# Three FFN down projections in Strassen's form over pairs of output blocks, on eight NeuronCores

## The chip, the cores and the metric

The kernel runs on the 8 cores of one Trainium2 chip. Each core works on 2048 of the 16,384 positions by itself; nothing is exchanged. The metric is the device time of the slowest core in microseconds (us), the median of the runs.

## What is computed

One layer on x of shape (2, 8192, 1024), fp32:

```
x = x + 0.5 * SwiGLU_1(rmsnorm(x))          # 1024 -> 2816 -> 1024: silu(h Wg) * (h Wu) @ Wd
h = rmsnorm(x); u = h @ W_in                # pool channels, q, k, v, 512 columns each
yA = pool_mixer(u_pool) @ w_branch_pool     # trailing means over 2, 4, 8, 16
yB = chunk_attention(q, k, v) @ w_branch_attn   # chunks of 64, 8 chunks back
x = x + (sigmoid(gateA) * yA + sigmoid(gateB) * yB) @ W_out
x = x + 0.5 * SwiGLU_2(rmsnorm(x))
out = rmsnorm(x)
```

## The kernel before

The features lie on the 128 partitions in 8 chunks of 128, the positions in the free dimension. A half ("sub", s = 0 or 1) is 512 positions; `xs` holds two halves of x in fp32, `hs` their normed bf16 chunks. The work is five FFN passes p and two mixer windows, in the order p = 0 (halo and second half, FFN 1), 1 (one half, FFN 1), window A, 2 (FFN 2), 3 (FFN 1 of the next 1024 positions), window B, 4 (FFN 2). Passes 0, 2, 3 and 4 have two halves.

The order on every engine is written out by hand: each of `tensor_engine`, `scalar_engine`, `vector_engine`, `gpsimd_engine` and `sync_engine` has its own loops, and they wait on each other through counted semaphores (`Count`: `did` numbers a step of work, `at` gives the number to wait for). `Turns` deals out buffers and PSUM banks 0 to 4 in turn (`BANK`), and the taker waits for what empties it. Banks 5 to 7 hold norm sums.

**The up projection** (`up`, lines 820, 1253, 1616) makes 22 tiles a(j, s) of 128 x 512 bf16 for each half, in `areg`. In passes 2 to 4 (`PAIRED`, line 197) it already has Strassen's form in nine of eleven weight loads: `paired` (lines 738, 1219, 1576) makes 14 products of 4 matmuls; GpSimd makes the sums of weight blocks (`block_sums`, line 532, four operations of 1024 elements), VectorE the sums of the inputs (`half_sums`, line 1561, into `th`, that is `Vt`).

**The down projection** (`down`, lines 869, 1276, 1655) is plain: for each of 8 output blocks m and each half one group of 22 matmuls of 512 columns (`down_group`, line 853), one weight load DNm of 2816 columns for both halves. VectorE adds half of the bank to x (`evict`, line 1637); ScalarE squares the new x (`square_summed`, line 1158), VectorE adds the squares of chunks 1 to 6 (`add`, line 1479) into one of the buffers of `ftmp`, and PE sums them over the partitions with a matrix of ones (`sum_rest`, line 656; `ones`, line 637); ScalarE makes Ln and Exp of it (`scale`, line 1171), VectorE applies it (`apply`, line 1455). The norms have names: GFA0 is the final norm of window A's half 0, G2B1 the mixer norm of window B's half 1, G1B0 and G1B1 are the first norms of the next 1024 positions, made ahead from `xp`, which the SP queue loads into the upper part of `areg`. The last pass takes its blocks 5 to 7 of half 1 in six quarter groups of 256 columns (`last_down`, line 877), so that less is left to do after the last matmul.

Side work is interleaved by ticks: `step(side)` runs one portion of a generator, and `later(n, work)` (line 1880) starts one after n ticks.

**Weights** go through the ring, five places of 4096 bf16 columns. `SLOT_LIST` is the order of all loads, `ring_places` (line 268) says where each goes and which earlier one must have been read. GpSimd issues them (`load`, line 523) and makes the sums between two loads (`stream`, line 548):

```
while True:
    k = load()
    if is_summed(k - 1) and is_summed(k - 2):
        block_sums(k - 1)
```

Of the kernel before, what the change touches and what calls it, by code (L numbers as in the profile page):

```python
# [217 lines left out]

def down_order(p):
# [14 lines left out]
def _def_list():  # L234
# [3 lines left out]
    def down(p):  # L238
        SLOT_LIST.extend((p, f"DN{PASS_F[p]}_{m}") for m in range(8))
# [16 lines left out]
RAW_SLOTS, SUM_SLOTS = (0, 1, 2), (3, 4)  # L256
# [5 lines left out]

def is_summed(k):
    ph, name = SLOT_LIST[k]
    return ph in PAIRED and name[:2] == "GU" and int(name.split("_")[1]) >= NHEAD


def ring_places():

    at, nth, freed_by = {}, {}, {}  # L270
    sums_at, sums_freed_by = {}, {}
    holds = {i: -1 for i in range(RING_SLOTS)}
    loads = {i: 0 for i in range(RING_SLOTS)}
    n_sums = 0
# [34 lines left out]
def build_nc(tables):  # L309
# [11 lines left out]
    with es:  # L321
# [10 lines left out]
        ring = sb("ring", [128, RING_SLOTS, SLOT_ELEMS], BF16)  # L332
# [112 lines left out]
        s_ring = [semaphore(f"slot{i}") for i in range(RING_SLOTS)]  # L445
# [25 lines left out]
        def sync_engine(e):  # L471
# [12 lines left out]
            q.wait_ge(s_ring[4], 16)  # L484
# [34 lines left out]
        def gpsimd_engine(e):  # L519
# [3 lines left out]
            def load():  # L523
                k = next(slots)
                i = SLOT_AT[k]
                o, size = SLOT_OFF[SLOT_LIST[k][1]]
                if SLOT_FREED_BY[k] >= 0:
                    q.wait_ge(s_mm, MM.at("slot", SLOT_FREED_BY[k]))
                e.dma_start(out=ring[:, i, 0:size], in_=wst[:, o:o + size]).then_inc(s_ring[i], 16)  # L529
                return k  # L530

            def block_sums(k):

                a, s = blocks_of(k), summed_of(k)
                q.wait_ge(s_ring[SLOT_AT[k]], 16 * SLOT_NTH[k])
                q.wait_ge(s_mm, MM.at("slot", SUMS_FREED_BY[k]))
# [1413 lines left out]
```

## Time and profile before

| | us |
|---|---|
| median of 3 runs (1449.81 to 1551.88) | 1449.89 |
| the profiled execution | 1449.45 |
| its span, slowest core (the cores: 1445.1 to 1447.5) | 1447.5 |
| PE busy | 1427.6 |
| DVE busy | 715.0 |
| ACT busy | 543.6 |
| POOL busy | 333.0 |

The span is what the profile covers; the profiled execution is 2 us longer. PE is TensorE, DVE VectorE, ACT ScalarE, POOL GpSimd, SP the queue that loads and stores x. L860 is line 860 of the kernel before. In a row of the timeline the first number is the start in us from the span's begin, the second how long the group lasts; the duration of one matmul in it overlaps the next.

### The profile page before, as it was taken

Reading aid. Unit: us, or ns where it says so; the run is one execution under the profiler, and the core shown is the slowest. Engines: PE = TensorE matmul, PEld = TensorE weight load, DVE = VectorE, ACT = ScalarE, POOL = GpSimd, SP = SyncE. Lnnn points to the kernel's source line nnn. Section 1 sums busy time; section 2 is a strip of 40 time slices with the busy share of each in tenths; the row PEclk is TensorE's granted clock in tenths of the full one; section 3 lists DMA queues with packets and bytes.
Section 4 is the critical chain, followed back from the end, with each engine's and each line's share of the span. In section 5 each row is a group of like instructions: output and inputs, shape, how many; then the busy total and the mean of one; then the engine's idle time right before and its main releaser. Section 6 shows DMA issues by size and latency. Waiting matters only on the chain.

```text
span 1447.5 us, 21202 instructions; the slowest of 8 cores (1445.1 to 1447.5 us)
## 1 busy us (share of the span) xinstructions
PE 1427.6 (99%) x7526; PEld 662.7 (46%) x7526; DVE 715.0 (49%) x1123; ACT 543.6 (38%) x845; POOL 333.0 (23%) x277
## 2 busy tenths in 40 slices
PE   8999999999999999999999999999999999999997
PEld 5444444444444444444444444444444444444445
DVE  2435545212346665565545565523637655555425
ACT  4213112311346743345513344411357534344312
POOL 3000000000000002477500268500000005477200
PEclk9999999999999999999999999999999999999999
DMA  9963345998841163354472894553440335344623
GB/s 198 185 132 56 61 78 89 188 175 143 134 88 30 18 118 71 84 91 88 79 161 40 215 188 90 89 101 66 85 86 2 59 47 100 59 88 91 108 51 117
DMA packets 32038, 142.93 MB, mean 99 GB/s; under 512 B 2880, under 2 KB 5312, under 8 KB 21568
## 3 DMA queue, kind: packets, MB, share of 16 engines
q0 software_dynamic: 19728, 119.28, 47.1%
q1 hardware_dynamic: 12208, 22.28, 4.7%
q8 instruction: 64, 1.05, 0.3%
q14 instruction: 38, 0.31, 0.1%
HBM read 248.25 MB, written 8.39 MB: 177 GB/s over the span
## 4 chain that ended last, share of the span: by engine, by line
PE 96%; DVE 1%; ACT 1%; DMA 1%; issue 1%; POOL 0%; DVEq 0%; ACTq 0%; POOLq 0%
PE ps L747 22%; PE ps L860 22%; PE ps L844 21%; PE ps L631 12%; PE ps L962 8%; PE ps L1025 4%; PE ps L1008 3%; PE ps L984 2%; PE ps L638 1%; DMA xs<-xT 1%; PE ps L907 1%; PE ps L721 0%; PE ps L923 0%; PE ps L697 0%; DVE areg L1459 0%
## 5 line engine op out<-in xcount | busy, mean ns | idle before, releaser
L860 PE MATMUL ps<-areg,ring 128*128 128x512 bf16 x1518 | 330.2, 379 | 0.0
L844 PE MATMUL ps<-hs,ring 128*128 128x512 bf16 x1376 | 298.7, 379 | 0.0
L529 POOL DMA_DIRECT2D ring<-wst x122 | 65.6, 540 | 992.4 <-PE ps L860 274.0
L860 PEld LDWEIGHTS ps<-areg,ring 128*128 128x128 bf16 x1518 | 148.6, 98 | 178.0
L747 PE MATMUL ps<-hs,ring 128*128 128x512 bf16 x864 | 209.5, 379 | 0.5 <-ACT ring L1228 0.4
L844 PEld LDWEIGHTS ps<-hs,ring 128*128 128x128 bf16 x1376 | 134.6, 98 | 162.2 <-issue 0.7
L747 PE MATMUL ps<-Vt,ring 128*128 128x512 bf16 x648 | 161.9, 379 | 0.8 <-DVE ftmp L1587 0.5
L1156 ACT ACTIVATE sqt<-xs 128x512 bf16<-128x512 f32 x89 | 56.0, 629 | 258.2 <-DVE xs L1652 174.1
L747 PEld LDWEIGHTS ps<-hs,ring 128*128 128x128 bf16 x864 | 84.4, 98 | 102.9 <-issue 1.6
L631 PE MATMUL ps<-areg,ring 128*128 128x512 bf16 (+1 forms) x544 | 117.0, 367 | 0.0
L747 PEld LDWEIGHTS ps<-Vt,ring 128*128 128x128 bf16 x648 | 63.3, 98 | 77.7 <-issue 1.7
L1652 DVE SCALAR_TENSOR_TENSOR xs<-ps,xs 128x512 f32<-128x512 f32 x53 | 36.6, 691 | 122.3 <-PE ps L860 122.2
L1228 ACT ACTIVATE ftmp<-ps 128x512 f32<-128x512 f32 x104 | 62.0, 597 | 75.0 <-PE ps L747 75.0
L1629 DVE TENSOR_TENSOR areg<-ftmp,ps 128x512 bf16<-128x512 f32 x46 | 31.4, 687 | 106.5 <-PE ps L844 82.8
L962 PE MATMUL ps<-hs,ring 128*128 128x512 bf16 x384 | 83.9, 379 | 0.0
L631 PEld LDWEIGHTS ps<-areg,ring 128*128 128x128 bf16 x544 | 50.9, 98 | 60.8 <-issue 1.0
L1766 DVE TENSOR_TENSOR ps<-ps,biasT 128x512 f32<-128x512 f32 (+1 forms) x80 | 43.7, 582 | 54.5 <-PE ps L984 54.5
L1270 ACT ACTIVATE ftmp<-ftmp 128x512 f32<-128x512 f32 x44 | 27.6, 629 | 101.9 <-DVE ftmp L1539 101.9
L1270 ACT ACTIVATE ftmp<-ps 128x512 f32<-128x512 f32 x46 | 27.5, 597 | 99.9 <-PE ps L844 99.8
L537 POOL TENSOR_TENSOR ring<-ring 128x1024 bf16<-128x1024 bf16 x27 | 57.8, 2141 | 30.0 <-DMA ring<-wst 29.6
L1025 PE MATMUL ps<-hs,ring 128*64 128x512 bf16 x512 | 64.4, 384 | 0.0
L631 PE MATMUL ps<-hs,ring 128*128 128x512 bf16 x256 | 60.5, 379 | 0.0
(139 smaller groups left out, 1597.5 us busy)
## 6 DMA issues: line engine op xcount, KB each, us to landing
ring<-wst POOLq DMA_DIRECT2D x80, 1024.0 KB, 10.4
ring<-wst POOLq DMA_DIRECT2D x40, 704.0 KB, 8.2
xs<-xT SPq DMA_DIRECT2D x3, 2048.0 KB, 22.5
outT<-xs SPq DMA_DIRECT2D x12, 512.0 KB, 12.7
areg<-xT SPq DMA_DIRECT2D x3, 1536.0 KB, 16.6
xs<-xT POOLq DMA_DIRECT2D x8, 512.0 KB, 13.5
outT<-xs SPq DMA_DIRECT2D x8, 256.0 KB, 2.5
ring<-wst POOLq DMA_DIRECT2D x6, 256.0 KB, 14.4
```

The lines of the kernel that those rows point to most:

```text
L529: e.dma_start(out=ring[:, i, 0:size], in_=wst[:, o:o + size]).then_inc(s_ring[i], 16)
L537: e.tensor_tensor(out=s[:, 0], in0=a[:, 1, :, 0], in1=a[:, 1, :, 1], op=ALU.add).then_inc(s_gps, GP.did("s1", k))
L631: ins = t.matmul(out, l(kc), r(kc), start=(kc == 0), stop=(kc == n - 1))
L747: ins = t.matmul(bank_ap(bank), lhs[:, c * 128:(c + 1) * 128], rhs(c), start=start and c == 0, stop=c == 3, skip_group_check=True)
L844: ins = t.matmul(bank_ap(b), ring[:, SLOT_AT[k], base + kc * 128:base + (kc + 1) * 128], hs[:, kc, cols], start=(kc == 0), stop=(kc == 7))
L860: ins = t.matmul(bank_ap(b), ring[:, sl, j * 128:(j + 1) * 128], a_ap(j, s), start=(j == 0), stop=(j == NJ - 1))
L962: ins = t.matmul(bank_ap(b), l, r, start=(kc == 0), stop=(kc == 7))
L1025: ins = t.matmul(ps[64 * e:64 * e + 64, b * 512:(b + 1) * 512], ring[:, SLOT_AT[k], w0:w0 + 64], hs[:, kc, s * 512:(s + 1) * 512], start=( ...
L1156: e.activation(out=sqt[:, i, :], in_=src, func=AF.Square).then_inc(s_act, AC.did("sq", nid, kc))
L1228: e.activation(out=wt_ap(i), in_=bank_ap(b), func=AF.Copy).then_inc(s_act, AC.did(n, p, jp, w))
L1270: e.activation(out=ftmp[:, i, :], in_=src, func=AF.Silu).then_inc(s_act, AC.did("silu", p, j, s))
L1766: e.tensor_tensor(out=near, in0=near, in1=biasT[:, 2 * p:2 * p + 2, t0:t0 + nn], op=ALU.add).then_inc(s_dve, DV.did("bias", w, i))
```

## The change

The down projection of passes 2, 3 and 4 takes output blocks 0 to 5 in three pairs. For a pair n (blocks 2n, 2n+1), the two halves of the 22 input tiles (low j < 11, high j >= 11) and the two halves of positions, seven products of 11 matmuls (m1 to m7, Winograd's variant) take the place of eight. Blocks 6 and 7 stay whole groups. The sequence of products and groups is `down_steps`:

```diff
+def down_steps(p):
+    first = ((6, 0), (6, 1), (7, 0), (7, 1)) if p == 2 else ((6, 0), (7, 0))
+    steps = [("whole", m, s) for m, s in first]
+    steps += [("m1", 0), ("m2", 0), ("m1", 1), ("m2", 1)]
+    steps += [(x, 0) for x in ("m6", "m5", "m7", "m3", "m4")]
+    if p == 2:
+        steps += [(x, 1) for x in ("m6", "m5", "m7", "m3", "m4")]
+        steps += [(x, 2) for x in ("m1", "m2", "m6", "m5", "m7", "m4", "m3")]
+    else:
+        steps += [(x, 1) for x in ("m6", "m5", "m7")]
+        steps += [("m1", 2), ("m2", 2), ("m6", 2), ("m4", 1), ("m7", 2), ("m4", 2), ("m5", 2), ("m3", 1), ("m3", 2)]
+    if p == 3:
+        steps += [("whole", 6, 1), ("whole", 7, 1)]
+    return steps
```

Products of a pair accumulate in one bank and are read in between: m1, then m6, m7 and m4 are added to bank "a", m3 to the bank of m5. After each, VectorE adds half of the bank to the x block to which the sum goes (`gather`), and the next product into that bank waits for it. Blocks 6 and 7 of half 1 in pass 4 are four quarter groups.

VectorE makes four sets of 11 half tiles (`half_diff`), each tile one subtraction of 512 columns, into `Vt`, `Kt`, `ftmp`, `rtmp`, `Pt`, `hs` and `areg`, all of them free at that time. The four weight sums of a pair (d1 to d4) are of 1408 columns; GpSimd makes those of pairs 0 and 1 in passes 3 and 4 and of pair 1 in pass 2, VectorE the others. Before d4 of pair 0 (in pass 2 before d1 of pair 1) GpSimd waits for the last half tile:

```diff
+            def down_sums(p, n):
...
+                e.tensor_tensor(out=s1, in0=low2, in1=high2, op=ALU.add).then_inc(s_gps, GP.did("d1", p, n))
+                q.wait_ge(s_gps, GP.at("d1", p, n))
+                e.tensor_tensor(out=s2, in0=s1, in1=low1, op=ALU.subtract).then_inc(s_gps, GP.did("d2", p, n))
+                e.tensor_tensor(out=low2, in0=low1, in1=low2, op=ALU.subtract).then_inc(s_gps, GP.did("d3", p, n))
...
+            def halves_done(p):
+                q.wait_ge(s_dve, DV.at("half", p, 2 if p == 2 else 3, HALF_J - 1))
...
+                    if kind == "down" and p != 2:
+                        if n == 2:
+                            down_sums(p, 0)
+                        if n == 4:
+                            halves_done(p)
+                            last_sum(p, 0)
+                        if n == 5:
+                            down_sums(p, 1)
+                            last_sum(p, 1)
+                    if kind == "down" and p == 2 and n == 4:
+                        halves_done(p)
+                        down_sums(p, 1)
+                        last_sum(p, 1)
```

On VectorE what stands between the steps is in `between`, and the loop in `paired_down`:

```diff
+            def between(p, x):
+                if p == 2:
+                    if x == ("whole", 6, 0):
+                        half_diff(2, 3, range(6))
+                    if x == ("whole", 6, 1):
+                        half_diff(2, 3, range(6, HALF_J))
+                        weight_sum(2, 0, 3)
+                    if x == ("whole", 7, 1):
+                        half_diff(2, 2, range(HALF_J))
+                    if x == ("m2", 0):
+                        weight_sum(2, 0, 4)
+                else:
+                    if x == ("whole", 7, 0):
+                        half_diff(p, 2, range(6))
...
+                if x == (("m4", 1) if p == 2 else ("m7", 1)):
+                    for i in (1, 2, 3):
+                        weight_sum(p, 2, i)
+                if x == ("m2", 2):
+                    weight_sum(p, 2, 4)
...
+            def paired_down(p, side):
+                half_diff(p, 0, range(HALF_J))
+                half_diff(p, 1, range(HALF_J))
+                if p == 2:
+                    weight_sum(2, 0, 1)
+                    weight_sum(2, 0, 2)
```

The ring becomes one stretch of 20480 columns with a place for each load by column, and ten semaphores; blocks 6 and 7 of passes 3 and 4 are loaded into the part of `areg` that `xp` used. The sums of squares of GFA0, GFA1, G2B0, G2B1 and GFB0 are kept in a PSUM bank in place of `ftmp`. G1B1 is summed by eight matmuls with ones. Norm GFA0 is scaled and applied in pass 3's up projection, not in pass 2's down projection. The side work and the quarters:

```diff
-            down(2, ahead(), apply_pairs("GFA0", *in_place(0)))
+            paired_down(2, later(22, apply_pairs("G1B1", xp_ap, lambda kc: hs_ap(kc, 1))))
-            up(3, later(2, apply_pairs("GFA1", *in_place(1))))
-            down(3, nothing(), apply_pairs("G2B0", *into_hs(0)))
+            up(3, later(3, itertools.chain(apply_pairs("GFA0", *in_place(0)), apply_pairs("GFA1", *in_place(1)))))
+            paired_down(3, later(25, apply_pairs("G2B0", *into_hs(0))))
...
+                evict_quarter(1, 6)
+                for k0 in (0, 2, 4):
+                    apply_quarter(0, k0)
                 evict_quarter(1, 7)
```

How the instructions stand. First VectorE at the start of pass 2's down projection, before (L1597 is the last product of the up projection, L1459 norm G1B0, L1652 an eviction, L1485 an add of squares):

```order
L1597 TENSOR_TENSOR areg<-ftmp,ps 128x512
L1459 SCALAR_TENSOR_TENSOR hs<-areg,cvt,ps 128x512 x6
L1459 SCALAR_TENSOR_TENSOR hs<-Pt,cvt,ps 128x512
L1459 SCALAR_TENSOR_TENSOR hs<-ftmp,cvt,ps 128x512
L1652 SCALAR_TENSOR_TENSOR xs<-ps,xs 128x512 x3
L1485 TENSOR_TENSOR ftmp<-ftmp,sqt 128x512
```

The same place of the changed kernel, from the last two half tiles of the third set on (L1964 is `half_diff`, L1979 to L1989 are `weight_sum`, L1933 an eviction, L2022 a gather, L1766 an add; from here on the lines are those of the changed kernel). Ahead of these rows stand, behind norm G1B0, 22 half tiles, two weight sums, eviction (6, 0), 6 half tiles, eviction (6, 1) and 3 half tiles:

```order
L1964 TENSOR_TENSOR rtmp<-areg,ftmp 128x512 x2
L1985 TENSOR_TENSOR ring<-ring 128x1408
L1933 SCALAR_TENSOR_TENSOR xs<-ps,xs 128x512
L1766 TENSOR_TENSOR ps<-ps,sqt 128x512
L1933 SCALAR_TENSOR_TENSOR xs<-ps,xs 128x512
L1964 TENSOR_TENSOR areg<-areg 128x512 x11
L1766 TENSOR_TENSOR ps<-ps,sqt 128x512
L2022 SCALAR_TENSOR_TENSOR xs<-ps,xs 128x512 x2
L1989 TENSOR_TENSOR ring<-ring 128x1408
L1766 TENSOR_TENSOR ps<-ps,sqt 128x512
L2022 SCALAR_TENSOR_TENSOR xs<-ps,xs 128x512 x2
L1766 TENSOR_TENSOR ps<-ps,sqt 128x512
```

Evictions that stood one behind the other with PE's groups now have 44 half tiles and four weight sums among them; the two gathers in one row are those of m1 and m2 of pair 0, and L1989 is d4 of pair 0.

GpSimd at the end of pass 3's up projection, before (L529 is a load, L537 to L545 are `block_sums`):

```order
L529 DMA ring<-wst 128x2816
L537 TENSOR_TENSOR ring<-ring 128x1024
L540 TENSOR_TENSOR ring<-ring 128x1024
L542 TENSOR_TENSOR ring<-ring 128x2x512
L545 TENSOR_TENSOR ring<-ring 128x1024
L529 DMA ring<-wst 128x2816 x7
L529 DMA ring<-wst 128x4096 x4
```

After the block sums of the last weight load of that pass, the changed kernel has (L684 is a load, L705 the last of the block sums, L718 to L721 are `down_sums`, L728 is `last_sum`):

```order
L705 TENSOR_TENSOR ring<-ring 128x1024
L684 DMA ring<-wst 128x2816
L718 TENSOR_TENSOR ring<-ring 128x1408
L720 TENSOR_TENSOR ring<-ring 128x1408
L721 TENSOR_TENSOR ring<-ring 128x1408
L684 DMA ring<-wst 128x2816 x2
L728 TENSOR_TENSOR ring<-ring 128x1408
L684 DMA ring<-wst 128x2816
L718 TENSOR_TENSOR ring<-ring 128x1408
L720 TENSOR_TENSOR ring<-ring 128x1408
```

GpSimd only loaded during a down projection; now eight sums stand between the loads, and the load of block 5 (the single one after L728) is behind d4 of pair 0.

## Rows read from the trace of the kernel before

**Rows 1.** The page, parts 1 and 2: busy time, granted clock in 40 slices.
```profile
span 1447.5 us, 21202 instructions; the slowest of 8 cores (1445.1 to 1447.5 us)
...
PE 1427.6 (99%) x7526; PEld 662.7 (46%) x7526; DVE 715.0 (49%) x1123; ACT 543.6 (38%) x845; POOL 333.0 (23%) x277
...
PEclk9999999999999999999999999999999999999999
```
**Rows 2.** The page, part 4: the chain that ended last, by engine.
```profile
PE 96%; DVE 1%; ACT 1%; DMA 1%; issue 1%; POOL 0%; DVEq 0%; ACTq 0%; POOLq 0%
```
**Rows 3.** Waits of PE: us in total, times, longest.
```profile
PE ps L984 <- ACT Pt L1380: 3.2, 2, 1.6
...
PE ps L747 <- DVE ftmp L1587: 0.5, 1, 0.5
PE ps L747 <- ACT ring L1228: 0.4, 1, 0.4
PE ps L747 <- DVE ring L1587: 0.3, 1, 0.3
```
**Rows 4.** Timeline of PE, start of pass 2's down projection.
```profile
726.18 45.27 PE L860 MATMUL ps<-areg,ring 128*128 128x512 bf16 x209
771.29 0.38 PE L638 MATMUL ps<-sqt,ones_bf 128*128 128x512 bf16 x1
```
**Rows 5.** Groups by line: busy us, mean ns of one.
```profile
L1597 DVE TENSOR_TENSOR areg<-ftmp,ps 128x512 bf16<-128x512 f32 x68 | 46.8, 688 | 11.3 <-ACT ftmp L1233 3.1 <-PE ps L747 2.8 <-DVE ps L1587 0.5
L1485 DVE TENSOR_TENSOR ftmp<-ftmp,sqt 128x512 f32<-128x512 f32 x53 | 36.3, 690 | 36.0 <-ACT sqt L1156 36.0
L1730 DVE TENSOR_TENSOR ftmp<-areg 128x1039 f32<-128x1039 f32 x8 | 9.9, 1242 | 14.7 <-ACT areg L1356 14.1
L545 POOL TENSOR_TENSOR ring<-ring 128x1024 bf16<-128x1024 bf16 x27 | 57.3, 2122 | 0.0
L568 POOL TENSOR_TENSOR areg<-areg,sqt 128x512 f32<-128x512 f32 x20 | 23.1, 1154 | 27.8 <-ACT sqt L1156 27.5 <-POOL areg L568 0.2
```
**Rows 6.** Timeline of DVE, start of pass 2's down projection.
```profile
727.26 0.69 DVE L1597 TENSOR_TENSOR areg<-ftmp,ps 128x512 bf16<-128x512 f32 x1
727.86 4.04 DVE L1459 SCALAR_TENSOR_TENSOR hs<-areg,cvt,ps 128x512 bf16<-128x512 f32 x6
731.81 0.74 DVE L1459 SCALAR_TENSOR_TENSOR hs<-Pt,cvt,ps 128x512 bf16<-128x512 f32 x1
...
733.13 0.69 DVE L1652 SCALAR_TENSOR_TENSOR xs<-ps,xs 128x512 f32<-128x512 f32 x1
735.96 0.69 DVE L1652 SCALAR_TENSOR_TENSOR xs<-ps,xs 128x512 f32<-128x512 f32 x1 [2.15 <-PE ps L860]
740.70 0.69 DVE L1652 SCALAR_TENSOR_TENSOR xs<-ps,xs 128x512 f32<-128x512 f32 x1 [4.05 <-PE ps L860]
742.22 0.69 DVE L1485 TENSOR_TENSOR ftmp<-ftmp,sqt 128x512 f32<-128x512 f32 x1 [0.82 <-ACT sqt L1156]
```
**Rows 7.** Line L1574 (half sums; ns min/median/max), and timeline at 820 us.
```profile
L1574 DVE TENSOR_TENSOR Vt<-hs,Vt x6: 1218/1218/1220, 608.0 to 1252.0; 128x2048 bf16<-128x2048 bf16 x6
L1574 DVE TENSOR_TENSOR Vt<-hs x3: 1220/1221/3089, 602.7 to 1239.7; 128x2048 bf16<-128x2048 bf16 x3
...
820.21 2.11 POOL L545 TENSOR_TENSOR ring<-ring 128x1024 bf16<-128x1024 bf16 x1
820.32 3.09 DVE L1574 TENSOR_TENSOR Vt<-hs 128x2048 bf16<-128x2048 bf16 x1
```
**Rows 8.** The page, part 6: weight loads, KB each, us from issue to landing.
```profile
ring<-wst POOLq DMA_DIRECT2D x40, 704.0 KB, 8.2
```
**Rows 9.** Timeline of PE and DVE at the end.
```profile
1431.44 0.27 PE L638 MATMUL ps<-sqt,ones_bf 128*128 128x256 bf16 x1 [0.64 <-ACT sqt L1313]
...
1436.57 2.56 PE L907 MATMUL ps<-areg,ring 128*128 128x256 bf16 x22
1438.97 0.27 PE L638 MATMUL ps<-sqt,ones_bf 128*128 128x256 bf16 x1
...
1439.25 0.42 DVE L1679 SCALAR_TENSOR_TENSOR xs<-ps,xs 128x256 f32<-128x256 f32 x1
1439.59 0.86 DVE L1687 SCALAR_TENSOR_TENSOR xs<-xs,cvt,ps 128x256 f32<-128x256 f32 x2
1441.70 3.22 DVE L1687 SCALAR_TENSOR_TENSOR xs<-xs,cvt,ps 128x256 f32<-128x256 f32 x8 [1.25 <-ACT ps L1306]
```

More of the change, by code:

```diff
@@ L254, with slot_kind @@
 SLOT_NO = {x: k for k, x in enumerate(SLOT_LIST)}
-RAW_SLOTS, SUM_SLOTS = (0, 1, 2), (3, 4)
+RING = RING_SLOTS * SLOT_ELEMS
+WHOLE_AT = tuple(i * SLOT_ELEMS for i in range(RING_SLOTS))
+HEAD_AT = WHOLE_AT[:2]
+SUM_AT = (14336, 17408)
+UNIT_AT = (17408, 14336, 11264, 8448, 5632, 2816, 0)
+AHEAD_AT = {"DN6": RING, "DN7": RING + DFF}
+N_RING_SEMS = 10
 def paired_jps(p):
     return range(NHEAD, NJ // 2) if p in PAIRED else range(0)
+def slot_kind(k):
+    if k < 0:
+        return None
+    ph, name = SLOT_LIST[k]
+    n = int(name.split("_")[1]) if "_" in name else -1
+    if ph in PAIRED:
+        if name[:2] == "DN":
+            return "down", n
+        return ("summed" if n >= NHEAD else "head"), n
+    return "plain", n
@@ L263, in is_summed @@
 def is_summed(k):
-    ph, name = SLOT_LIST[k]
-    return ph in PAIRED and name[:2] == "GU" and int(name.split("_")[1]) >= NHEAD
+    kind = slot_kind(k)
+    return kind is not None and kind[0] == "summed"
 def ring_places():
[L270 to L274, printed above, removed]
-    for k, (ph, name) in enumerate(SLOT_LIST):
-        if ph in PAIRED and (name[:2] == "GU" or name[-2:] == "_0"):
-            allowed = RAW_SLOTS
+    at, freed_by, sums_at, sums_freed_by = {}, {}, {}, {}
@@ L300 @@
+        if kind == "summed" and n == NJ // 2 - 1:
+            sums_at[k], sums_freed_by[k] = put((SUM_AT[n % 2],), 3072, (k, 0), ("slot", k))
+    return at, freed_by, sums_at, sums_freed_by
+SLOT_AT, SLOT_FREED_BY, SUMS_AT, SUMS_FREED_BY = ring_places()
+SLOT_SEM = {k: k % N_RING_SEMS for k in range(len(SLOT_LIST))}
+SLOT_NTH = {k: sum(x % N_RING_SEMS == k % N_RING_SEMS for x in range(2, k + 1)) for k in range(len(SLOT_LIST))}
 UNITS = [([(-1, 0, 4)], (0, 128, 128), True),
@@ L877, in last_down @@
+            def paired_down(p, side):
+                for x in down_steps(p):
+                    if x[0] == "whole":
+                        down_group(p, x[1], x[2], nothing, side)
+                    else:
+                        if x == ("m3", 2) and p == 3:
+                            sum_rest("G2B0")
+                        half_product(p, *x)
+                        step(side)
+                        BANK.next = 0
             def last_down():
-                order = down_order(4)[:13]
@@ L910, in last_down @@
                     if n == 0:
-                        sum_rest("GFB0")
+                        for m in late:
+                            quarter_sums(m)
                     else:
@@ L1441, in scalar_engine @@
             w_out("A")
[L1442 to L1445 removed]
+            up(2, scale_far("G1B0", 20, 4), {1: "G3A1"})
+            paired_down(2, scale_far("G1B1", 9, 3))
+            up(3, nothing(), {1: "GFA0", 3: "GFA1"})
+            paired_down(3, nothing())
             w_in("B")
```

483 lines of the change are left out of this document (366 added, 117 removed).

## The prediction

> **What bounds the kernel now.** I read the engines' busy time first [rows 1]. TensorE (PE) is busy 1427.6 of 1447.5 us, its granted clock stands at 9 tenths or more (the level of 2.4 GHz) in every slice, and VectorE (DVE), ScalarE (ACT) and GpSimd (POOL) are busy half the span or less. The chain that ended last is 96% PE [rows 2], and PE's waits are few: the longest of all is 1.6 us [rows 3]. So the time is the number of matmuls times their pitch, plus the end; a gain comes from fewer matmuls, and a loss from any wait put in front of PE. Now 209 matmuls of 512 columns start at 726.18 and the next instruction at 771.29 [rows 4]: 45.11 / 209 = 0.2158 us each. In the last quarters 22 matmuls of 256 columns take 1438.97 - 1436.57 = 2.40 us, 0.109 each [rows 9].
>
> **What the change removes.** In each of the last three FFN passes three pairs of output blocks take 7 x 11 matmuls in place of 8 x 11: 33 fewer. Passes 2 and 3 lose 33 of 512 columns each, 66 x 0.2158 = 14.24 us. Pass 4 has four quarter groups where it had six, so it loses 11 of 512 columns and 44 of 256: 11 x 0.2158 + 44 x 0.109 = 7.17 us. The look-ahead norm G1B1 is now summed by eight matmuls with ones where four did it: 4 x 0.2158 = 0.86 us more. Net 20.55 us off PE, all of it on the path. Nothing else on PE changes its count.
>
> **What it adds.** Per pass: 44 subtractions on DVE of 512 bf16 elements with both inputs in SBUF (half tiles), 12 weight sums of 1408 elements, on POOL or DVE, and 26 evictions and gathers where 16 evictions stood. None of these sizes is in the trace; I take them from rows [rows 5]. DVE needs 690 ns for 512 fp32 elements and 1242 for 1039, so 1.047 ns per element and 154 ns fixed; 2048 bf16 elements in 1218 ns less 154 are 0.52 ns per element. So 512 bf16 take 0.154 + 0.266 = 0.42 us, and 1408 take 0.885. Successive DVE starts come closer than durations: six of 0.74 end within 4.04 us [rows 6], a pitch 0.08 under the duration. I take 0.335 and 0.80. The ends for the small subtraction are 0.27 (no fixed part) and 0.61 (the pitch of a 512-element fp32 operation). On POOL 512 fp32 elements take 1.154 and 1024 bf16 take 2.120, so 1408 take 2.120 + 384 x 0.00189 = 2.84 us (ends 2.12 and 4.24, twice the nearest row).
>
> The Trainium skill (VectorE: DVE Perf Modes, "The DRAIN you can't avoid") says that a next DVE operation does not start until the pipe is empty; by that the pitch would be the duration, 0.42. The six operations above overlap by 0.08 each, so rows go against it; the result it would give is rival B.
>
> **Where the additions meet PE.** T is the start of a down projection. A product of 11 matmuls (half product) takes 2.37 us, a whole group 4.75. An eviction starts 0.28 after its group's last matmul (735.96 against 726.18 + 9.50), and an add that needs ACT's square starts 1.52 after the eviction's start (740.70, 742.22) [rows 6]. DVE's last work of the up projection ends such that the next starts at T + 1.68 (727.86).
>
> Pass 3 and 4: DVE subtracts 22 tiles (T+1.7 to 9.1), evicts blocks 6 and 7 (9.1, 9.8), then goes through 22 more between gathers and adds: 6, 5, 6, 5 tiles end at 12.4, 15.3, 17.9, 20.8. It gathers m6 of pair 0 at 22.9 to 23.6; PE wants that for m7 at 9.5 + 4 x 2.37 + 2 x 2.37 = 23.7. It fits, by 0.1. POOL makes pair 0's first sums before T, waits for the tiles (20.9), and then does d4 (to 23.8), issues a load (24.5), d1 and d2 of pair 1 (to 30.4). PE wants d2 at 9.5 + 9 x 2.37 = 30.8. It fits, by 0.4. The weights land in time: a 704 KB load takes 8.2 us [rows 8] and is issued at least 12 us ahead of its use. What is late is small. In pass 4 the product m1 uses the bank of block 6, free at T+9.8 where PE comes at 9.5: 0.3. In pass 3 the first group uses a bank read by the product before the last: 0.2; m6 of pair 2 waits for a gather behind three weight sums: 0.15. At the end of pass 3 the last two of the eight G2B0 norms stand behind block 7's eviction, at T' + 0.9 and + 1.55 where PE wants chunks 6 and 7 of the next stage at 1.3 and 1.5: 0.85. GFA0's in-place norms now all run in pass 3's up projection, three pairs in its first paired step, where DVE has 12 x 0.69 = 8.3 of 12.1 us: 0.35. Together 1.85 us.
>
> Pass 2: before its first eviction DVE also applies norm G1B0, to T+6.95 (733.13) [rows 6]. Then 22 tiles (14.3), two weight sums (15.9), block evictions with 11 tiles and one weight sum between them, to 21.65; eviction (7,0), an add 1.52 later, eviction (7,1) from 23.8, 11 tiles (28.1), an add, and the gather of m1 of pair 0 from 28.7 to 29.4. PE wants that at 19.0 + 4 x 2.37 = 28.5: 0.9 us of wait. Next comes a DVE weight sum at 29.9. But POOL has begun pair 1's sums at 28.2, when the tiles were done. A DVE operation with both inputs in SBUF does not run beside a POOL operation: the half sum at 820.32 took 3.09 us where the same operation takes 1.22, and POOL's had run from 820.21 to 822.32 [rows 7]. So the weight sum starts at about 31.1 and DVE reaches the gather of m6 at 35.3 to 36.0 (an add waits for a square before it), where PE, already 0.9 late, wants it at 34.15: 1.9 more. Without the lock it would be 0.7. Pass 2: 2.8 us. The bounds of this term are 0 (ACT and DVE gaps shorter than read) and 5.
>
> The Trainium skill (GPSIMD Engine Reference, "Specifications") names this contention: the SBUF interface is shared with VectorE, for DVE operations with two SBUF inputs. The row above agrees and adds that the wait is for the whole operation. By it alone the change should be worst where both engines sum at once; in passes 3 and 4 POOL waits for the tiles, and no such pair stands together.
>
> The end: before, the last eviction starts 0.28 after the last matmul (1439.25, 1438.97) and the end follows 8.25 later (span 1447.5) [rows 9]. Now six quarter norms stand right before it, behind ACT's scale of the first half, which waits for the square of quarter block (1,6). Reckoned from the first quarter: gathers and four pairs of GFB0 norms at 0.66 each hold DVE to 8.6; square, Ln and Exp to 10.5; six norms at 0.39 to 12.9. PE ends at 10.25, so the last eviction is 2.65 late instead of 0.28: 2.4 us more, less the 0.6 wait at 1431.44 that goes: 1.8.
>
> **The sum**, against the profiled execution of 1449.45 us (span 1447.5; the median of the runs is 1449.89): - 20.55 + 1.85 + 2.8 + 1.8 = - 14.1, so 1435.35; I say 1435.4. What a measurement of this kernel tells from no change is about 2%, 29 us; this is 1%.
>
> **Rivals.**
> A, everything is hidden: pass 2's waits and the end's cost nothing, as PE's few waits in the up projections suggest [rows 3]. 1449.45 - 20.55 + about 1.5 = 1430.4. Against it: the end has no slack at all, and pass 2's DVE queue is full to T+28.
> B, DVE's small subtractions come at 0.42, or weights or POOL sums slip by as much. 44 x 0.085 = 3.7 us later in each pass, and in passes 3 and 4 only 0.1 to 0.4 of it is covered: + 3.4 + 3.4 + 3.7 = 10.5, so 1446. For it: every instruction of the second 11 waits on one of the first. POOL sums at their upper end of 4.24 give much the same: three of them stand between the tiles and d2, 4.2 us in pass 3 and in pass 4, of which 0.4 is covered.
> C, slower than before: the subtractions run at one element per cycle, as fp32 ones do (690 ns, pitch 0.61) [rows 5], since some tiles lie in buffers declared fp32 and read as bf16. 44 x 0.275 = 12.1 us in each pass, not covered: 1435.4 + 36 = 1471. It decides from a pitch of about 0.45 on: 1449.45 is reached when 14 us are added over 132 subtractions, 0.11 each. Against it: bf16 half sums run at 0.52 ns per element.
> D, the change doesn't save what it says: PE at 0.2158 per matmul is at its pitch, so products of 11 with other operands cost the same; 96% of the chain is PE [rows 2]. I see nothing for it.
>
> **Chances.** Forecast (1431 to 1440): 0.58. A: 0.15. B and the like (1440 to 1449): 0.20. C and other losses: 0.06. D: 0.01. The range goes from 1429.5 to 1446. A gain of over 2% would need 29 us where only 20.55 are removed: 0.01. A loss of over 2% needs some 50 us of new waits, beyond C: 0.03.
>
> **What would show it.** In the profile after: some 121 fewer matmuls in the down projections at an unchanged pitch, and PE's waits of a few us in all, named as DVE gathers (m6, m7 of pair 0 in pass 2), one small wait for hs at the start of the input projection of window B, and 11 us instead of 8.5 from the last 256-column matmul to the end. A subtraction of 0.42 us and a POOL sum of 2.84. Wrong would be: waits of several us in passes 3 and 4, POOL named as what PE waits for, a subtraction at 0.69, or an end within 9 us.

## The result, and the profile after the change

| | before | after |
|---|---|---|
| median of the runs | 1449.81 us | 1465.20 us |
| profiled execution | 1449.45 us | 1466.76 us |
| span of its slowest core | 1447.5 us | 1464.8 us |
| spans of its 8 cores | 1445.1 to 1447.5 | 1454.4 to 1464.8 |
| mean granted clock of its cores | .997 to .998 | .989 to .995 |

The changed kernel is 1.1% slower: ratio 1.011, 95% interval 1.0091 to 1.013. It was forecast at 1435.4 us, with a range up to 1446. In some executions the cores of one die, or of both, run at a lower granted clock and take longer; the medians and ratios here and below leave these executions out. The page of the slowest core, parts 1, 2 and 4:

```profile
span 1464.8 us, 21345 instructions; the slowest of 8 cores (1454.4 to 1464.8 us)
...
PE 1416.2 (97%) x7409; PEld 652.2 (45%) x7409; DVE 792.6 (54%) x1293; ACT 545.0 (37%) x846; POOL 391.9 (27%) x297
...
PEclk9999999999999999999999999999999989999998
...
PE 89%; DVE 5%; issue 2%; DMA 1%; ACT 1%; POOL 0%; DVEq 0%; ACTq 0%; POOLq 0%
```

PE has 117 instructions fewer than in [rows 1], but its busy time fell by 11.4 us only, the clock has an 8 in two slices (that of w_out in window B, and the last) where every slice had a 9, and DVE now has 5% of the chain [rows 2]. Waits of PE after (us in total, times, longest), which answer to [rows 3]:

```profile
PE ps L834 <- DMA ring<-wst: 11.2, 1, 11.2
PE ps L1129 <- DVE xs L2022: 8.0, 5, 2.0
PE ps L1129 <- DVE xs L1933: 4.9, 2, 4.3
PE ps L841 <- ACT sqt L1596: 3.3, 1, 3.3
...
PE ps L943 <- DVE areg L1910: 1.3, 1, 1.3
```

L834 is the plain chain of eight matmuls, L1129 a half product, L2022 a gather, L1933 a block eviction. The longest wait is in no down projection. It is w_out of window B. PE there, then its windows of 10 us (the column behind POOL's is the granted clock), then POOL, after and before:

```profile
1208.20 17.09 PE L834 MATMUL ps<-areg,ring 128*128 128x512 bf16 x72 [11.17 <-DMA ring<-wst]
```
```profile
1190.00:1200.00 10.00, 7.04 (x33) 3.01 (x31) 5.58 (x9) 1.98 (x3) 2.10 (x4) 1.00 0.00 0
1200.00:1210.00 10.00, 1.80 (x5) 0.73 (x6) 0.00 (x0) 0.00 (x0) 0.54 (x2) 0.54 0.99 156
1210.00:1220.00 10.00, 10.00 (x46) 4.37 (x45) 3.46 (x5) 3.15 (x5) 3.46 (x3) 0.95 1.01 159
```
```profile
1197.75 2.84 POOL L684 DMA_DIRECT2D ring<-wst  x5 [55.71 <-PE ps L834]
```
```profile
1180.94 2.13 POOL L529 DMA_DIRECT2D ring<-wst  x4 [41.96 <-PE ps L631]
```

POOL issues loads in order. After the change it stands for 55.71 us at the load of WO0, w_out's first weights, whose place (12288) is in window B that of GB3, the last gate weights; it then issues five loads at once (WO0, WO1 and three of pass 4), and PE has wanted the first of them since 0.7 us before. Before, the queue moved on 16.8 us earlier, with WO0 the first of its four loads: WO0 then had the place of GB2, which is read before GB3, and only the load of pass 4 that took GB3's place came later. In the new ring the down blocks of 2816 elements leave IN0 and IN2, the first loads of window B, at 8448 and 12544, each across two of the old places; the later loads fall on other places than before, and GB3 and WO0 both come to 12288. The clock in the waiting window is 0.54 (between the 1.2 and the 2.4 GHz level), and the 72 matmuls behind it take 17.09 us where 72 x 0.2158 is 15.5.

The second place is the start of pass 4's down projection (T = 1375.51). POOL, DVE and PE:

```profile
1351.66 1.10 POOL L684 DMA_DIRECT2D areg<-wst  x2
1352.74 1.08 POOL L684 DMA_DIRECT2D ring<-wst  x2
...
1372.88 2.85 POOL L718 TENSOR_TENSOR ring<-ring 128x1408 bf16<-128x1408 bf16 x1 [8.17 <-DMA ring<-wst]
1375.88 2.84 POOL L720 TENSOR_TENSOR ring<-ring 128x1408 bf16<-128x1408 bf16 x1
1378.69 3.02 POOL L721 TENSOR_TENSOR ring<-ring 128x1408 bf16<-128x1408 bf16 x1
```
```profile
1377.18 7.82 DVE L1964 TENSOR_TENSOR Vt<-areg 128x512 bf16<-128x512 bf16 x11
...
1388.62 1.28 DVE L1933 SCALAR_TENSOR_TENSOR xs<-ps,xs 128x512 f32<-128x512 f32 x2
```
```profile
1375.51 9.66 PE L1054 MATMUL ps<-areg 128*128 128x512 bf16 x44
1389.44 12.56 PE L1129 MATMUL ps<-areg,ring 128*128 128x512 bf16 x44 [4.28 <-DVE xs L1933]
```
```profile
1390.00:1400.00 10.00, 10.00 (x36) 3.97 (x34) 7.44 (x20) 1.25 (x2) 0.00 (x0) 0.73 0.03 6
```

Four loads of 704 KB are issued within 2.2 us, POOL's first sum waits for one of them until 1372.88, and its three sums end at T + 6.2. DVE's first 11 half tiles run beside them and take 7.82 us. The transfers are not what slows them: from 1377.2 to 1381.7, while the sums ran, the DMA engines moved nothing and DVE worked on 3 operations, and in the 3.3 us behind, with DMA busy at 0.63 of its time, on 11. So blocks 6 and 7 are evicted 4.0 us late, PE waits for a bank, and its next 44 matmuls take 12.56 us instead of 9.66, at a granted clock of 0.73 (the window of 10 us above). In pass 3 the same tiles took 6.76 us and PE waited 0.60 and 1.76. Pass 2, waits of PE, and DVE's fourth weight sum of pair 0:

```profile
755.98 0.38 PE L1129 MATMUL ps<-Vt,ring 128*128 128x512 bf16 x1 [0.97 <-DVE xs L2022]
762.83 2.53 PE L1129 MATMUL ps<-areg,ring 128*128 128x512 bf16 x11 [1.51 <-DVE xs L2022]
789.80 0.38 PE L1129 MATMUL ps<-Vt,ring 128*128 128x512 bf16 x1 [1.77 <-DVE xs L2022]
796.74 3.63 PE L1129 MATMUL ps<-areg,ring 128*128 128x512 bf16 x11 [2.03 <-DVE xs L2022]
```
```profile
756.55 2.03 DVE L1989 TENSOR_TENSOR ring<-ring 128x1408 bf16<-128x1408 bf16 x1
```

The first two were forecast (0.9 and 1.9), and so was the weight sum held up by POOL's (2.03 us, where the next one took 0.88). The other two waits were not forecast. The end, beside [rows 9]: PE's last 256-column group, and DVE from the norms to the last:

```profile
1451.59 2.57 PE L1183 MATMUL ps<-areg 128*128 128x256 bf16 x22
1453.99 0.27 PE L841 MATMUL ps<-sqt,ones_bf 128*128 128x256 bf16 x1
```
```profile
1454.15 2.44 DVE L2083 SCALAR_TENSOR_TENSOR xs<-xs,cvt,ps 128x256 f32<-128x256 f32 x6 [1.41 <-ACT ps L1589]
1456.51 0.42 DVE L2075 SCALAR_TENSOR_TENSOR xs<-ps,xs 128x256 f32<-128x256 f32 x1
```

The last eviction starts 2.52 us after the last matmul (2.65 was forecast).

### The profile page after: what moved, and what is told of

Read it like the earlier page. It is cut to its first block, busy times and chain, and to the rows that moved or that the text cites. A ratio compares the mean times of both kernels' runs of the same rounds, so it can differ in the third digit from the quotient of the medians.

```text
span 1464.8 us, 21345 instructions; the slowest of 8 cores (1454.4 to 1464.8 us)
## 1 busy us (share of the span) xinstructions
PE 1416.2 (97%) x7409; PEld 652.2 (45%) x7409; DVE 792.6 (54%) x1293; ACT 545.0 (37%) x846; POOL 391.9 (27%) x297
## 4 chain that ended last, share of the span: by engine, by line
PE 89%; DVE 5%; issue 2%; DMA 1%; ACT 1%; POOL 0%; DVEq 0%; ACTq 0%; POOLq 0%
PE ps L943 21%; PE ps L1040 20%; PE ps L834 12%; PE ps L1054 9%; PE ps L1129 8%; PE ps L1238 7%; PE ps L1301 4%; PE ps L1284 2%; PE ps L1260 2%; PE ps L841 1%; DMA xs<-xT 1%; DMA ring<-wst 1%; DVE xs L2022 1%; PE ps L917 0%; DVE hs L1740 0%
## 5 line engine op out<-in xcount | busy, mean ns | idle before, releaser
L684 POOL DMA_DIRECT2D ring<-wst x118 | 63.7, 541 | 891.5 <-PE ps L1040 252.2
L1040 PE MATMUL ps<-hs,ring 128*128 128x512 bf16 x1376 | 299.1, 379 | 0.8 <-ACT ftmp L1547 0.8
L943 PE MATMUL ps<-hs,ring 128*128 128x512 bf16 x864 | 209.5, 379 | 2.0 <-DVE areg L1910 1.3
L1054 PE MATMUL ps<-areg,ring 128*128 128x512 bf16 x616 | 133.6, 379 | 0.0
L834 PE MATMUL ps<-areg,ring 128*128 128x512 bf16 (+1 forms) x544 | 118.6, 370 | 11.2 <-DMA ring<-wst 11.2
L1054 PEld LDWEIGHTS ps<-areg,ring 128*128 128x128 bf16 x616 | 60.3, 98 | 72.7
L1129 PE MATMUL ps<-areg,ring 128*128 128x512 bf16 x330 | 78.5, 393 | 8.4 <-DVE xs L1933 4.9
L1238 PE MATMUL ps<-hs,ring 128*128 128x512 bf16 x384 | 84.3, 379 | 1.2 <-DVE hs L1740 1.2
L834 PEld LDWEIGHTS ps<-areg,ring 128*128 128x128 bf16 x544 | 51.1, 98 | 73.3 <-issue 14.5
L2022 DVE SCALAR_TENSOR_TENSOR xs<-ps,xs 128x512 f32<-128x512 f32 x66 | 44.9, 686 | 44.0 <-PE ps L1129 43.6
```

The lines of the kernel that those rows point to most:

```text
L684: e.dma_start(out=slot_ap(k, 0, size), in_=wst[:, o:o + size]).then_inc(s_ring[i], 16)
L834: ins = t.matmul(out, l(kc), r(kc), start=(kc == 0), stop=(kc == n - 1))
L943: ins = t.matmul(bank_ap(bank), lhs[:, c * 128:(c + 1) * 128], rhs(c), start=start and c == 0, stop=c == 3, skip_group_check=True)
L1040: ins = t.matmul(bank_ap(b), slot_ap(k, base + kc * 128, base + (kc + 1) * 128), hs[:, kc, cols], start=(kc == 0), stop=(kc == 7))
L1054: ins = t.matmul(bank_ap(b), slot_ap(k, j * 128, (j + 1) * 128), a_ap(j, s), start=(j == 0), stop=(j == NJ - 1))
L1129: ins = t.matmul(bank_ap(b), w[:, i * 128:(i + 1) * 128], rows(i), start=first and i == 0, stop=i == HALF_J - 1, skip_group_check=True)
```

## The experiments

Line numbers in the rows of a variant are its own, up to 15 above those of the kernel that it is made from. "Before" in a comparison was run beside the variant and had medians of 1448.9 to 1449.8 us.

**e1: WO0 and WO1 change places in window B.**

```diff
-            places = (WHOLE_AT[3 + int(name[-1])],)
+            places = (WHOLE_AT[3 + int(name[-1])] if ph == "A" else WHOLE_AT[4 - int(name[-1])],)
```

> The changed kernel with the two places of w_out's weights in window B exchanged: WO0 at 16384, freed by GA1, WO1 at 12288, freed by GB3. Theory (the loss is the late load): the 11.2 us wait of PE at line 834 goes, and with it the slow stretch behind it, where 72 matmuls took 17.09 us instead of 15.5, so 1.6 more: 1465.2 - 12.8 = 1452.4 us, 1450 to 1455. WO1's load, issued when GB3 is free, takes some 8 to 10 us beside the 13.9 us of WO0's 64 matmuls, so no new wait over 1 us. Rival 1 (the loss is the lower granted clock, .989 to .995 against .998, and the wait only its sign): the cores stay 8 us apart and the time is above 1459. Rival 2 (any load there comes late because the memory is busy): PE waits 5 us or more for WO1 and the time is 1458 to 1462.

Measured: 1456.62 us, 8.6 less than the changed kernel; ratio to before 1.0055 (1.0043 to 1.0068). The 11.2 us wait at WO0 is gone, but the time is 4.2 us above the forecast and outside its range, since WO1, now the load behind GB3, is late too. The expectation had 64 matmuls in front of WO1; w_out goes through all eight blocks of one half first, so PE wants it after 32, 6.9 us. On four cores it came 1.5 to 1.75 us late and the span was 1443 to 1447; on the other four 3.85 to 4.1 us late and 1453 to 1455. One of each (cores 1 and 7):

```profile
1200.29 8.79 PE L834 MATMUL ps<-areg,ring 128*128 128x512 bf16 x40 [1.65 <-DMA ring<-wst]
```
```profile
1205.56 11.36 PE L834 MATMUL ps<-areg,ring 128*128 128x512 bf16 x40 [3.85 <-DMA ring<-wst]
```

So neither the theory nor a rival holds whole. Rival 2 had a part (a wait for WO1, of 4 us and not 5 or more), and of rival 1 the cores' distance came (11.7 us), but not the time. The wait of 3.85 us cost 2.57 more in the matmuls behind it, the one of 1.65 nothing. Which cores are late is no accident: in each of the pairs 0/1, 2/3, 4/5 and 6/7 it is the core whose POOL issued WO1 second, by its own clock (1192.45 on core 1 and 1198.63 on core 0, for one). The same holds for the wait at WO0 in the changed kernel (8.5 to 8.9 us on the first core of a pair, 11.0 to 11.7 on the second). What the two cores of a pair share is shown by no run.

**e2: the kernel before, with that wait added.**

```diff
+                if SLOT_LIST[k] == ("B", "WO0"):
+                    q.wait_ge(s_mm, MM.at("slot", SLOT_NO["B", "GB3"]))
```

> The kernel before with one wait more on POOL: the load of w_out's first weights in window B is issued only when the last gate weights (GB3) have been used, as the ring places of the changed kernel make it. Theory: PE waits 9 to 11 us at the first w_out matmul of window B and is slow for a moment behind it (1.6 us): 1449.9 + 11 to 13 = 1461 to 1463 us, in a kernel without any half products. Rival (the wait belongs to the denser changed kernel, its POOL sums and its ring of 704 KB loads, not to the release): the load is hidden as before and the time stays within 3 us of 1449.9.

Measured: 1462.15 us, as forecast, 13.2 more than before; ratio 1.0097 (1.0083 to 1.0112).

```profile
1204.93 17.85 PE L633 MATMUL ps<-areg,ring 128*128 128x512 bf16 x72 [11.14 <-DMA ring<-wst]
```

The late load alone costs 13.2 us in a kernel that has no half product; on the slowest core it is 11.1 of wait and 2.3 of slow matmuls. The rival (it belongs to the denser kernel) falls.

**e3: e1, and in passes 3 and 4 the loads of blocks 6 and 7 are issued behind that of gate/up block 5.**

```diff
                 k = next(slots)
...
+                early = kind == "down" and n >= 6 and SLOT_LIST[k][0] in (3, 4)
+                if not early:
+                    issue(k)
+                if kind == "summed" and n == 5 and SLOT_LIST[k][0] in (3, 4):
+                    for m in (6, 7):
+                        issue(SLOT_NO[SLOT_LIST[k][0], f"DN{PASS_F[SLOT_LIST[k][0]]}_{m}"])
```

> e1 with the loads of down blocks 6 and 7 of the last two passes (which have places of their own beyond the ring) issued behind that of gate/up block 5 instead of right ahead of block 0's, so that two loads of 704 KB are under way there instead of four. Theory: POOL's d1 of pair 0 doesn't wait 7 to 8 us for a load, its three sums end before the half tiles begin, the 11 half tiles take about 3.8 us instead of 6.8 and 7.8, and in pass 4 the 4.28 us wait for the eviction of block 6 goes with the slow stretch behind it (44 matmuls in 12.56 us instead of 9.5), in pass 3 waits of 0.6 and 1.8 us: 5 to 9 us off e1, so 1443 to 1447 us. Rival 1 (the half tiles are slow on their own, whatever POOL does): sums end early, half tiles still take 6 us or more, and the time is within 2 us of e1. Rival 2 (the loads take their 8 us each whatever is beside them, d1 still waits): the same as e1.

Measured: 1450.08 us, 6.5 less than e1, which is within the 5 to 9 forecast; the time itself is above its range, as e1 is. Ratio to before 1.0012 (1.0003 to 1.0021). Pass 4, POOL, DVE and PE (core 0):

```profile
1354.49 2.87 POOL L728 TENSOR_TENSOR ring<-ring 128x1408 bf16<-128x1408 bf16 x1
...
1360.32 2.85 POOL L731 TENSOR_TENSOR ring<-ring 128x1408 bf16<-128x1408 bf16 x1
```
```profile
1366.96 3.77 DVE L1974 TENSOR_TENSOR Vt<-areg 128x512 bf16<-128x512 bf16 x11
```
```profile
1375.17 9.66 PE L1139 MATMUL ps<-areg,ring 128*128 128x512 bf16 x43 [0.23 <-DVE xs L1943]
```

The first sum doesn't wait for a load, the sums end before the half tiles begin, these take 3.77 us, and PE waits 0.23, near the 0.3 of the prediction. Both rivals fall. The edit moved both the sums and the transfers, but the trace tells them apart: in the 3.8 us from 1366.9 on, in which the half tiles run at full pace, the DMA engines were busy 0.93 of the time.

**e4: e1, with edits in pass 2 and at the end.**

```diff
-                if x == (("m4", 1) if p == 2 else ("m7", 1)):
+                if p == 2 and x in (("m7", 1), ("m3", 1), ("m4", 1)):
+                    weight_sum(2, 2, 1 + (("m7", 1), ("m3", 1), ("m4", 1)).index(x))
+                if p != 2 and x == ("m7", 1):
                     for i in (1, 2, 3):
                         weight_sum(p, 2, i)
...
                         halves_done(p)
+                        q.wait_ge(s_dve, DV.at("d4", p, 0))
                         down_sums(p, 1)
...
-                for k0 in (0, 2, 4):
+                evict_quarter(1, 7)
+                for k0 in (0, 2, 4, 6):
                     apply_quarter(0, k0)
-                evict_quarter(1, 7)
-                apply_quarter(0, 6)
...
-            paired_down(2, later(22, apply_pairs("G1B1", xp_ap, lambda kc: hs_ap(kc, 1))))
+            paired_down(2, later(25, apply_pairs("G1B1", xp_ap, lambda kc: hs_ap(kc, 1))))
```

> e1 with three edits at two other places. Pass 2: DVE's three weight sums of pair 2 are spread over three steps instead of one block; the second scale's norm products begin three steps later; POOL's sums of pair 1 begin only behind DVE's fourth sum of pair 0. End: the eviction of the last quarter product stands ahead of the eight norm products of the quarter before. Theory: in pass 2 the waits of 1.77 and 2.03 us and the slow 11 matmuls behind (3.63 instead of 2.54 us) go, 4.5 us, and of the first two, 0.97 and 1.51, about half, 1.2; at the end the last eviction comes within 0.5 us of the last matmul, and DVE's 16 norm products, 6.4 us, set the end: 1.3 us less. Sum 7 us: 1445.5 us, 1443 to 1448. Rival 1 (DVE has too much to do in pass 2, and the waits only move to other steps): the waits of PE on DVE in pass 2 still sum to 5 us or more, and only the end gains. Rival 2 (the end is bound by the transfers out, not by DVE): the end keeps its 10.8 us behind the last matmul.

Measured: 1449.57 us, 7.0 less than e1, as forecast; the time itself is above its range, as e1 is. Ratio to before 1.0004 (0.9995 to 1.0013). PE's waits in pass 2 (core 1), all that are left of four:

```profile
754.15 0.38 PE L1130 MATMUL ps<-Vt,ring 128*128 128x512 bf16 x1 [0.99 <-DVE xs L2025]
759.97 2.53 PE L1130 MATMUL ps<-areg,ring 128*128 128x512 bf16 x11 [0.48 <-DVE xs L2025]
```

Waits of 6.3 us became 1.5, and the one in front of the second product lost 1.0 because DVE's fourth weight sum of pair 0 no longer stood beside a sum of POOL (it took 0.88 us instead of 2.03). At the end the last eviction starts 0.3 us after the last matmul. Both rivals fall.

**e6: the places of window B written out**, so that GB0 and GB1 free the places of WO0 and WO1.

```diff
+B_AT = {"IN0": 8448, "IN2": 12544, "PW": 16384, "GA0": 8192, "GA1": 4096, "GB0": 12288, "GB1": 16384, "GB2": 0,
+        "GB3": 8192}
...
-        elif (ph, name) in (("B", "IN0"), ("B", "IN2")):
-            places = (8448 if name == "IN0" else 12544,)
+        elif ph == "B" and name in B_AT:
+            places = (B_AT[name],)
```

> The changed kernel with all of window B's later ring places written out, so that both WO0 and WO1 take places that the first two branch loads (GB0, GB1) free, as in window A, and no load of w_out waits for GB3. In e1 WO1 still came late: 1.5 to 1.75 us of waiting on the cores that ended at 1443 to 1447 us, 3.85 to 4.1 on those that ended at 1453 to 1455, where the 40 matmuls behind the wait took 11.36 instead of 8.79 us. Theory: no wait for weights at w_out on any core; the slowest core gains 4 + 2.6 us on e1's 1456.6, less what the later waits keep: 1450 us, 1448 to 1452. Rival (the loads of the pass behind, moved earlier, take the memory and something else comes late): a new wait on DMA of 2 us or more, 1455 to 1458.

Measured: 1453.28 us, 3.3 less than e1; ratio to before 1.0028 (1.0018 to 1.0037). No core waits for weights at w_out any more. The profiled run's slowest core (7) now waits longer at the second place:

```profile
1361.17 2.85 POOL L720 TENSOR_TENSOR ring<-ring 128x1408 bf16<-128x1408 bf16 x1 [9.43 <-DMA ring<-wst]
```
```profile
1377.74 11.98 PE L1131 MATMUL ps<-areg,ring 128*128 128x512 bf16 x44 [5.54 <-DVE xs L1935]
```

That is 1.5 us more than e1's 4.04 there, and POOL waits for its load 9.43 us where it waited 7.93. So the rival's mechanism (something behind comes late instead) has a part, though not at its price. The time is 3.3 us above the forecast and outside its range, and this is part of it.

**e7: e6 with the edits of e3 and e4.**

> e6 with the edits of e3 (loads of blocks 6 and 7 earlier) and of e4 (pass 2's weight sums spread, end reordered). Each was worth 6.5 to 7 us on e1 (1456.6, 1450.1, 1449.6). Theory (the losses are separate waits and add up): 1450 - 6.5 - 7 = 1436.5 us, 1434 to 1439, which is what the half products were to save less the waits left; every core within 4 us of the others. Rival (they share one cause, the clock that falls after a wait, so that the sum is less than the parts): 1440 to 1444.

Measured: 1437.97 us; ratio to before 0.9922 (0.991 to 0.9934), 0.8% faster. The page, part 1, and DVE at the start of pass 4's down projection:

```profile
span 1437.4 us, 21347 instructions; the slowest of 8 cores (1432.2 to 1437.4 us)
...
PE 1410.1 (98%) x7409; PEld 651.3 (45%) x7409; DVE 784.9 (55%) x1293; ACT 545.0 (38%) x846; POOL 389.6 (27%) x297
```
```profile
1358.04 3.77 DVE L1977 TENSOR_TENSOR Vt<-areg 128x512 bf16<-128x512 bf16 x11
```

The losses add up (1453.3 less 6.5 and 7.0 is 1439.8); the cores are again within 5.2 us of each other (4 were forecast) and their clock is .997 to .998. The rest of 1.8 us may be e6's longer wait in pass 4, which e3's edit takes away whole.

**e8: e7, and pass 2's third group of half tiles in pieces of six and five around the first gather.**

```diff
                     if x == ("whole", 7, 1):
-                        half_diff(2, 2, range(HALF_J))
+                        half_diff(2, 2, range(6))
+                    if x == ("m1", 0):
+                        half_diff(2, 2, range(6, HALF_J))
```

> e7 with one edit more: in pass 2 the third group of eleven half tiles is made in two pieces, six ahead of the first gather and five behind it, so that the gather which frees the bank of m6(0) isn't behind eleven tiles (3.7 us). Theory: PE's wait of 0.98 us there falls to under 0.3: 0.7 us less than e7. Rival (the gather waits anyway for the norm's sum ahead of it, or the pieces push the tiles of m6/m5 too late): the wait stays or moves one step on, the same as e7 within 0.5 us.

Measured: 1437.97 us, ratio to before 0.9924 (0.991 to 0.9938): no change against e7. The wait of 0.98 us is gone and the next one has grown from 0.48:

```profile
759.22 2.53 PE L1142 MATMUL ps<-areg,ring 128*128 128x512 bf16 x11 [1.42 <-DVE xs L2039]
```

The rival holds: DVE has more to do in front of that gather than PE leaves it, wherever the tiles stand.

**e9: e7, with POOL's sums of pair 0 made beside the half tiles** (passes 3 and 4), behind two more loads, all weights long landed.

```diff
-                        if n == 2:
+                        if n == 4:
+                            q.wait_ge(s_dve, DV.at("half", p, 0, 0))
                             down_sums(p, 0)
-                        if n == 4:
                             halves_done(p)
```

> e7 with POOL's three weight sums of pair 0 in the last two passes made on purpose beside DVE's half tiles: they stand behind the loads of blocks 3 and 4 and start when the first half tile is done; all their weights have landed long before. Theory (POOL's operation on two SBUF operands and DVE's hold each other up): the 11 half tiles of the first group, 3.77 us in e7, take 7 to 8 us, PE waits 3 us or more for the eviction of block 6 in both passes, its 44 matmuls behind take 11 us or more instead of 9.66, and the time is e7's 1438.0 + 2 x (3.5 + 1.7) = 1448 us, 1444 to 1451. Rival (the half tiles of the changed kernel were slow because of the transfers that landed beside them): half tiles under 4.5 us, no wait over 1 us, the time within 1.5 us of e7.

Measured: 1455.39 us, 17.4 more than e7; ratio to before 1.0048 (1.0032 to 1.0063). Pass 4, POOL, DVE and PE (core 3):

```profile
1363.92 3.10 POOL L730 TENSOR_TENSOR ring<-ring 128x1408 bf16<-128x1408 bf16 x1 [0.60 <-DVE Vt L1977]
1367.17 2.84 POOL L732 TENSOR_TENSOR ring<-ring 128x1408 bf16<-128x1408 bf16 x1
1369.98 3.02 POOL L733 TENSOR_TENSOR ring<-ring 128x1408 bf16<-128x1408 bf16 x1
```
```profile
1363.23 11.72 DVE L1977 TENSOR_TENSOR Vt<-areg 128x512 bf16<-128x512 bf16 x11
```
```profile
1379.39 11.62 PE L1142 MATMUL ps<-areg,ring 128*128 128x512 bf16 x44 [8.18 <-DVE xs L1946]
```

The direction is the theory's, and the size is above its range (10 us forecast): the tiles take 11.72 us, 7.95 more than their 3.77 in e7, while POOL works for 8.96. Three of the eleven take 3.07 us each, one beside each sum: such a tile ends only when the sum does. PE waits 5.49 us in pass 3 and 8.18 in pass 4, and the matmuls behind lose 1.8 and 2.0 us more; these four make the 17.4. The rival (transfers) falls: in e7 the DMA engines were busy 0.65 of the time in which the tiles took 3.77 us.

## Why the prediction was wrong

By stage, from the starts and ends of the matmuls in PE's timeline (the slowest core of each: before core 3, after core 5, e7 core 6), in us against before:

| stage | before | predicted | after | e7 |
|---|---|---|---|---|
| up to pass 2's down projection | 726.2 | 0 | + 0.2 | + 0.9 |
| pass 2, down | 77.5 | - 3.5 | + 1.7 | - 5.0 |
| pass 3, up | 137.3 | + 0.35 | + 3.5 | + 4.2 |
| pass 3, down | 76.6 | - 6.8 | - 4.1 | - 6.7 |
| window B and pass 4, up | 342.3 | + 0.85 | + 14.3 | + 3.1 |
| pass 4, down to the last quarter | 79.1 | - 7.5 | - 0.6 | - 7.6 |
| end | 8.5 | + 2.4 | + 2.3 | + 1.0 |
| sum | 1447.5 | - 14.1 | + 17.3 | - 10.1 |

- **The removed matmuls** were sized right. In e7 the down projections of passes 3 and 4 give 6.7 and 7.6 us (6.8 and 7.5 forecast), and PE has the 117 instructions fewer that the forecast counts (121 less the 4 of G1B1). Its busy time is 17.5 us under before's, not 20.55; where the other 3 us are, no run shows. Rival D is out.
- **The step that failed** is "The weights land in time: a 704 KB load takes 8.2 us and is issued at least 12 us ahead of its use". It was argued for the down blocks alone, from a median. The new ring moves every load of window B as well, for which the sum has no term and the text no reason, and there WO0 was issued after its use was due: 13.2 us by e2, the largest part of the 31.4 between + 17.3 and - 14.1. And four loads issued together took up to 20 us for the second pair (1352.74 to 1372.88), not 8.2.
- **From that followed the second failure**, "POOL makes pair 0's first sums before T", and "no such pair stands together" of the lock. The lock was read in [rows 7], priced in pass 2 and then ruled out in passes 3 and 4 by a start time that rests on the 8.2 us. In pass 4 it cost 4.28 us of wait (0.3 forecast) and 2.9 us of slow matmuls behind; e3 and e9 show the cause. Rival B named weights and sums that slip, but sized them at 3.4 us a pass and for another chain (the sums between the tiles and d2).
- **Pass 2** was walked through to m7 of pair 0: 0.97 and 1.51 us came where 0.9 and 1.9 were forecast. It was not walked to pair 2. There three weight sums and two norm products stand ahead of one gather, and the fourth weight sum, four more norm products and the cast ahead of a later one: 1.77 and 2.03 us, and 1.1 of slow matmuls. e4 took them away.
- **Pass 3, up**: 0.35 forecast, 3.5 measured, of which 2.4 are three waits (0.84 for ACT's second scale, 1.31 and 0.27 for DVE) and 0.65 three sums of squares that had stood in pass 2. This is in e7 too, with one wait for POOL's block sums more (0.74 us; in pass 4's up projection another of 1.17), and is where the next gain would be; no run tried it.
- **The end and the input projection** were right: 10.8 us from the last 256-column matmul to the end (11 forecast), and 1.16 us of waits for hs (0.85).
- **Sizes of operations**, each with no other engine in its way: a half tile took 0.42 us at a pitch of 0.335, a DVE weight sum 0.88, a POOL sum 2.85, all as worked out. The section of the Trainium skill (VectorE: DVE Perf Modes, "The DRAIN you can't avoid") from which the prediction takes a pitch as long as the duration says in the same place that a next operation which isn't held starts earlier; these rows agree with that. So rival C, the one slower case, was wrong in its mechanism though the kernel is slower.
- **What no term had**: the clock. Three waits of the changed kernel (11.17, 4.28 and 2.03 us) were followed by slow matmuls, 1.6, 2.9 and 1.1 us.
- **That e7 comes within 3 us of the 1435.4** does not bear the sum out term by term: e4's edits give 1.5 us in pass 2 and 1.4 at the end that the forecast didn't have, and 7 us are lost before pass 2's down projection, in pass 3's up projection and up to the end of pass 4's, which it didn't have either.

## What to carry to other kernels

When a change gives buffers of a shared ring new places or sizes, list for every later load, in stages that the change doesn't touch too, what frees its place and when it is wanted; a load that waits behind the last reader of its place can cost more than the change saves. A queue that both loads and computes passes each delay on: issue loads that have places of their own well before the burst, and a sum's start time is that of its last load, not the median's. Sums on POOL must end before a run of two-operand SBUF work on DVE begins, or be counted into it nearly in full (7.95 of 8.96 us in e9).

## What the runs showed of the hardware

- PE's clock after a wait. In pass 4, on all cores of the changed kernel and its variants, the 44 matmuls behind a wait of at most 2.62 us took 9.66 us, and behind one of 4.04 us or more 11.2 to 12.6. Behind the waits between (2.71 to 3.58 us) they took 9.66 us on seven cores and 11.1 to 11.3 on nine, and the longer wait was not always the costlier: 2.71 us was followed by 11.34, 3.50 by 9.66. In the window behind the 4.28 us one the granted clock was 0.73, between the two levels. In pass 2, after 2.03 us the 11 matmuls behind took 2.53 us on some cores and 3.6 to 4.2 on others. By this, and by the loads below, equal programs on eight cores part company: in e1 by 12 us, in e7 by 5.
- While a POOL operation on SBUF operands ran, DVE's operations with two SBUF inputs stood nearly still: 11 of them took 3.77 us alone, 7.82 beside 4.5 us of sums (pass 4 after), and 11.72 beside 8.96 us. The Trainium skill (SBUF — State Buffer, "SBUF: two separate sides") states that one of the two engines gets the shared port pair for its whole instruction and the other is blocked; these rows agree.
- The same load of 1 MB came 1.5 us late on one core and 4.1 on another when each core issued four at once (e1). In the changed kernel and in e1 to e4, in all 20 cases the core of a pair (0/1, 2/3, 4/5, 6/7) that issued its burst first, by its own clock, waited less at w_out: 8.4 to 9.4 us against 10.6 to 11.7 behind five loads, 1.4 to 1.9 against 3.8 to 4.5 behind four.
